# Gate and up products of two feed-forward networks by blocks: seven products for eight

## What was changed

In the fb_ stage a new function takes the place of ffn_stage. It cuts the gate and up products into 2 x 2 blocks: the weights of a chunk into gate and up by even and odd groups of the width, x by even and odd groups and by the two halves of the tokens. Seven products of blocks (each 4 x 3 matmuls of 264 columns) replace eight. The weights need four sums of blocks in each chunk, of which GpSimd makes one (a21 + a22) and VectorE three; x needs four sums for each network. Seven results are put together in PSUM and SBUF by ScalarE (one copy) and VectorE. The norm's factor is applied to gate ahead of the silu and, for up, to the result of the second product. The second product runs in two parts, each after 11 chunks, and its results are added to h in both, so gh and gl hold half of the inner width. The number of its matmuls is unchanged. The next stage's norm takes other PSUM banks. Code that the fences leave out rounds the pieces on ScalarE, loads them, and makes further residues in the same form.

```diff
...
+def blocked_ffn_stage(tag, at, n, parts, following):
+    G_AT, U_AT, S_AT, W_COLS = 0, 2 * 4 * P, 4 * 4 * P, 7 * 4 * P
+    B21, B22, B11, T1, T3, T2, T4 = range(7)
+    BANK = {1: 0, 6: 1, 4: 2, 2: 3, 5: 4, 7: 5, 3: 6}
+    NORM_BANK = 6
...
+                def first_sum(H, i, b, count, used):
+                    pool.wait_ge(landed[b], count)
+                    pool.wait_ge(split, used)
+                    _, _, a21, a22 = raw_parts(raw[:, b, :])
+                    pool.tensor_tensor(cols(ws[:, 0, :], P), a21, a22, ALU.add).then_inc(s1_on, 1)
...
+                WEIGHTS = {"a11": (G_AT, 2 * P), "a12": (G_AT + P, 2 * P), "s3": (U_AT, 2 * P),
+                           "a22": (U_AT + P, 2 * P), "s1": (S_AT, P), "s2": (S_AT + 4 * P, P),
+                           "s4": (S_AT + 8 * P, P)}
+                FACTORS = {1: ("a11", B11), 2: ("a12", B21), 3: ("s4", B22), 4: ("a22", T4), 5: ("s1", T1),
+                           6: ("s2", T2), 7: ("s3", T3)}
+                def part_of(m_, slot, m):
+                    w, x = FACTORS[m_]
+                    w_at, step = WEIGHTS[w]
+                    cs = slice(w_at + m * step, w_at + m * step + P)
+                    for n_, (wv, xv) in enumerate(((wh, xh), (wh, xl), (wl, xh))):
+                        last = pe.matmul(acc[:, BANK[m_], 0:HN], wv[:, slot, cs], xv[:, m, x, :],
+                                         start=m == 0 and n_ == 0, stop=m == 3 and n_ == 2)
+                    return last
+                def product(m_, slot):
+                    for m in range(4):
+                        last = part_of(m_, slot, m)
+                    return last
+                def first_chunk(p):
+                    H = 2 * p
+                    if p:
+                        pe.wait_ge(split, splits(H, 0, 4))
+                        pe.wait_ge(dn_h, KC * H)
+                    for m in range(3):
+                        pe.wait_ge(x_lo, 1 + 4 * p + m + 1)
+                        if p == 0:
+                            pe.wait_ge(split, 1 + m + 1)
+                        for m_ in (1, 2, 6, 5):
+                            part_of(m_, 0, m)
+                    pe.wait_ge(dn_h, 1 + KC * H)
+                    for m in range(3):
+                        part_of(7, 0, m)
+                    pe.wait_ge(x_lo, 1 + 4 * p + 4)
+                    if p == 0:
+                        pe.wait_ge(split, 1 + 4)
+                    part_of(1, 0, 3).then_inc(m1, 1)
+                    part_of(2, 0, 3)
+                    part_of(6, 0, 3).then_inc(m6, 1)
+                    part_of(5, 0, 3)
+                    part_of(7, 0, 3).then_inc(m7, 1)
+                    pe.wait_ge(sq_on, 1 + (KC - 1) * (p + 1))
+                    for q, ts in enumerate((lo_t, hi_t)):
+                        last = pe.matmul(acc[:, NORM_BANK + q, 0:HN], ones[:, :], ssum[:, ts], start=True,
+                                         stop=True)
+                    last.then_inc(summed, 1)
+                    product(4, 0).then_inc(m4, 1)
+                    pe.wait_ge(rooted, 1 + p + 1)
+                    product(3, 0).then_inc(m3, 1)
+                def chunk(H, i, s_):
+                    before = of(H, i) - 1
+                    pe.wait_ge(split, splits(H, i, 4))
+                    pe.wait_ge(m1_on, before)
+                    product(1, s_).then_inc(m1, 1)
+                    pe.wait_ge(gates_on, before)
+                    product(2, s_)
+                    pe.wait_ge(u_on, before)
+                    product(6, s_).then_inc(m6, 1)
+                    pe.wait_ge(ups_on, before)
+                    product(5, s_)
+                    pe.wait_ge(t_on, before)
+                    if isinstance(i, int):
+                        pe.wait_ge(dn_h, 1 + KC * H)
+                    product(7, s_).then_inc(m7, 1)
+                    pe.wait_ge(gated, before)
+                    product(3, s_).then_inc(m3, 1)
+                    product(4, s_).then_inc(m4, 1)
...
+                def square(p, k):
+                    act.wait_ge(sq_on, 1 + (KC - 1) * p + max(k - 1, 0))
+                    if k == 0:
+                        if p == 0:
+                            act.wait_ge(x_lo, 1 + 4)
+                        last = act.activation(ssum[:, :], h[:, k, at:at + n], ACT.Square)
+                    else:
+                        for piece, ts in sq_parts:
+                            last = act.activation(piece, h[:, k, at + ts.start:at + ts.stop], ACT.Square)
+                    last.then_inc(squared, 1)
...
+                def window(H, i, s_, count):
+                    act.wait_ge(m4, of(H, i) - 1)
+                    round_gate(1 - s_, count)
+                    copy_m1(H, i)
+                    round_g(H, i - 1)
+                    weights_of_chunk(H, i + 1, 1 - s_)
+                    silu(H, i)
...
+                def x_sums(p, m):
+                    g = gain[:, parts[p][1], 2 * m + 1:2 * m + 2]
+                    xt = sums_of_x(p)
+                    dve.drain()
+                    dve.wait_ge(xs_on, 1 + 4 * p + m + 1)
+                    dve.tensor_tensor(xt[:, 0, :], xs[:, hi_t], xs[:, lo_t], ALU.subtract)
+                    dve.scalar_tensor_tensor(xt[:, 1, :], h[:, 2 * m + 1, at + HN:at + n], g, xs[:, hi_t],
+                                             ALU.mult, ALU.subtract)
+                    dve.drain()
+                    dve.tensor_tensor(xt[:, 2, :], xt[:, 1, :], xs[:, lo_t], ALU.add)
+                    dve.drain()
+                    dve.scalar_tensor_tensor(xt[:, 3, :], h[:, 2 * m + 1, at:at + HN], g, xt[:, 2, :],
+                                             ALU.mult, ALU.subtract).then_inc(t_made, 1)
+                def x_rests(p, m):
+                    g = gain[:, parts[p][1], 2 * m + 1:2 * m + 2]
+                    dve.wait_ge(x_hi, 1 + 4 * p + m + 1)
+                    dve.tensor_tensor(xl[:, m, B11, :], xs[:, lo_t], xh[:, m, B11, :].bitcast(F32),
+                                      ALU.subtract).then_inc(xs_used, 1)
+                    dve.scalar_tensor_tensor(xl[:, m, B21:B22 + 1, :].rearrange("p a c -> p (a c)"),
+                                             h[:, 2 * m + 1, at:at + n], g,
+                                             xh[:, m, B21:B22 + 1, :].rearrange("p a c -> p (a c)").bitcast(F32),
+                                             ALU.mult, ALU.subtract)
+                    dve.wait_ge(t_hi, 1 + 4 * p + m + 1)
+                    dve.tensor_tensor(xl[:, m, T1:T4 + 1, :], sums_of_x(p), xh[:, m, T1:T4 + 1, :].bitcast(F32),
+                                      ALU.subtract).then_inc(x_lo, 1)
+                def add_square(p, k):
+                    if k == 0:
+                        return
+                    dve.wait_ge(squared, 1 + KC * p + k + 1)
+                    for piece, ts in sq_parts:
+                        last = dve.tensor_tensor(ssum[:, ts], ssum[:, ts], piece, ALU.add)
+                    last.then_inc(sq_on, 1)
+                    dve.drain()
+                def sums(b, count):
+                    dve.wait_ge(s1_on, count)
+                    a11, a12, a21, a22 = raw_parts(raw[:, b, :])
+                    s1, s2, s4 = (cols(ws[:, n_, :], P) for n_ in range(3))
+                    dve.tensor_tensor(s2, s1, a11, ALU.subtract).then_inc(w_sums, 1)
+                    dve.tensor_tensor(a21, a11, a21, ALU.subtract)
+                    dve.drain()
+                    dve.tensor_tensor(s4, a12, s2, ALU.subtract).then_inc(w_sums, 1)
+                def rest_gate(b, count):
+                    dve.wait_ge(rounded, count)
+                    dve.tensor_tensor(cols(wl[:, b, G_AT:U_AT], P), gate_cols(raw[:, b, :]),
+                                      cols(wh[:, b, G_AT:U_AT].bitcast(F32), P), ALU.subtract).then_inc(split, 1)
...
+                def add_u(H, j):
+                    dve.wait_ge(m1_on, of(H, j))
+                    dve.wait_ge(m6, of(H, j))
+                    dve.tensor_tensor(gate[:, hi_t], acc[:, BANK[6], 0:HN], gate[:, lo_t], ALU.add
+                                      ).then_inc(u_on, 1)
+                def add_t(H, j):
+                    dve.drain()
+                    dve.wait_ge(m7, of(H, j))
+                    dve.tensor_tensor(t_sum, acc[:, BANK[7], 0:HN], gate[:, hi_t], ALU.add).then_inc(t_on, 1)
+                    dve.drain()
+                    dve.tensor_tensor(cols(gate[:, :], HN), acc[:, GATE_BANKS, 0:HN], cols(gate[:, :], HN),
+                                      ALU.add).then_inc(gates_on, 1)
+                def add_last(H, j):
+                    dve.drain()
+                    dve.wait_ge(m3, of(H, j))
+                    dve.tensor_tensor(gate[:, hi_t], acc[:, BANK[3], 0:HN], gate[:, hi_t], ALU.add)
+                    dve.drain()
+                    dve.tensor_tensor(gate[:, :], gate[:, :], rstd[:, :], ALU.mult).then_inc(gated, 1)
+                def ups(H, j):
```

(62 more changed lines are left out.)

353 lines of the change are left out of this document (added).

## The computation

```python
def _rms_norm(x, g=None, eps=1e-6):
    return x * lax.rsqrt(jnp.mean(x * x, axis=-1, keepdims=True) + eps) * g

def _swiglu(x, wi, wo):
    a, b = jnp.split(x @ wi, 2, axis=-1)
    return (jax.nn.silu(a) * b) @ wo

# layer 0, end, and layer 1, start
h = h + 0.5 * _swiglu(_rms_norm(h, ln_ffn2[0]), ffn2_wi[0], ffn2_wo[0])
h = h + 0.5 * _swiglu(_rms_norm(h, ln_ffn1[1]), ffn1_wi[1], ffn1_wo[1])
```

## Where the time went without the edit

| quantity | value |
|---|---|
| time, median of 3 | 3590.64 us (3588.1 to 3594.0) |
| the profiled execution | 3589.41 us, span 3587.6 us |
| TensorE matmuls, busy share of the span | 97% |
| VectorE, ScalarE, GpSimd, busy share | 49%, 37%, 17% |
| granted clock of TensorE, mean | 0.986 of full speed |
| TensorE waiting for a residue of fb_ weights | 3.2 us, once |
| first and last matmul of the fb_ stage start | 737.8 us, 1514.2 us |

### Its profile

How to read it: one execution, slowest core, us unless ns; L and a number is a source line. 1 busy time by engine, 2 the same in 40 slices (tenths; PEclk the granted TensorE clock), 3 DMA queues, 4 the chain that set the end, 5 groups by cost and what they waited for, 6 DMA issues and landing times. The chain is left out here.

```text
span 3587.6 us, 51567 instructions
## 1 busy us (share of the span) xinstructions
PE 3472.8 (97%) x20402; PEld 2960.2 (83%) x20402; DVE 1758.1 (49%) x2512; ACT 1336.1 (37%) x1853; POOL 620.9 (17%) x671
## 2 busy tenths in 40 slices
PE   8999999899999999999999999999989999899998
PEld 7999977799999999954668888888866777778886
DVE  5443377554434443347835444543289543544433
ACT  4332367443323332134634432433231243334321
POOL 0000122200000000001117655520032322320000
PEclk9999999899999999999999999999999999999999
DMA  4422411022222222220013233322244421332222
GB/s 169 143 86 81 147 54 54 22 93 92 86 82 101 94 83 83 86 90 21 25 47 106 106 113 131 117 107 91 72 147 144 145 64 42 136 111 95 104 84 80
DMA packets 124082, 334.91 MB, mean 93 GB/s; under 512 B 15192, under 2 KB 58456, under 8 KB 107957
## 3 DMA queue, kind: packets, MB, share of 16 engines
q1 hardware_dynamic: 120884, 324.90, 26.3%
q0 software_dynamic: 3072, 8.39, 0.6%
HBM read 316.36 MB, written 25.40 MB: 95 GB/s over the span
## 5 line engine op out<-in xcount | busy, mean ns | idle before, releaser
L371 PE MATMUL acc<-fb_xh,fb_wh 128*128 128x264 f32 x1408 | 287.5, 285 | 3.2 <-DVE fb_wl L554 3.2
L371 PE MATMUL acc<-fb_xl,fb_wh 128*128 128x264 f32 x1408 | 288.0, 286 | 0.0
L371 PE MATMUL acc<-fb_xh,fb_wl 128*128 128x264 f32 x1408 | 287.8, 286 | 0.0
L371 PE MATMUL acc<-fd_xh,fd_wh 128*128 128x512 f32 x704 | 275.5, 391 | 3.2 <-DVE fd_wl L554 3.2
L371 PE MATMUL acc<-fd_xl,fd_wh 128*128 128x512 f32 x704 | 274.5, 390 | 0.0
L371 PE MATMUL acc<-fd_xh,fd_wl 128*128 128x512 f32 x704 | 274.5, 390 | 0.0
L446 ACT ACTIVATE fb_wh<-fb_raw 128x2048 fp32r<-128x2048 f32 (+1 forms) x74 | 124.7, 1686 | 284.7 <-PE acc L430 172.3
L371 PEld LDWEIGHTS acc<-fb_xh,fb_wh 128*128 128x128 f32 x1408 | 219.9, 189 | 3.6 <-DVE fb_wl L554 3.4
L371 PEld LDWEIGHTS acc<-fb_xl,fb_wh 128*128 128x128 f32 x1408 | 219.0, 189 | 0.0
L371 PEld LDWEIGHTS acc<-fb_xh,fb_wl 128*128 128x128 f32 x1408 | 219.0, 189 | 0.0
L549 DVE TENSOR_TENSOR fb_wl<-fb_raw,fb_wh 128x2048 fp32r<-128x2048 f32 (+1 forms) x74 | 148.3, 2004 | 142.1 <-ACT fb_wh L446 141.2
(11 more groups left out here) (567 smaller groups left out, 9139.9 us busy)
## 6 DMA issues: line engine op xcount, KB each, us to landing
fb_raw<-wi_dram SPq DMA_DIRECT2D x42, 1024.0 KB, 4.7
fd_raw<-wi_dram SPq DMA_DIRECT2D x42, 1024.0 KB, 4.8
fb_raw<-wo_dram SPq DMA_DIRECT2D x32, 704.0 KB, 4.0
fd_raw<-wo_dram SPq DMA_DIRECT2D x32, 704.0 KB, 4.0
fa_raw<-wi_dram SPq DMA_DIRECT2D x20, 1024.0 KB, 4.7
ff_raw<-wi_dram SPq DMA_DIRECT2D x20, 1024.0 KB, 4.7
fa_raw<-a_qkv_dram SPq DMA_DIRECT2D x24, 512.0 KB, 4.0
m_raw<-gate_w_dram SPq DMA_DIRECT2D x24, 512.0 KB, 3.4
```

Source lines behind the costliest of these rows:

```text
L371: last = pe.matmul(acc[:, up_base(p, b) + 2 * a + q, 0:w], x[:, k, a, :], part[:, k, t0:t0 + w], start=k == 0 and part is xh and x is wv, ...
```

## On the chip

Change in run time: +1.7%.

The kernel takes 3650.82 us (3649.2 to 3652.6) where it took 3589.95 in the runs beside it: +61 us, ratio 1.0166 [1.0151, 1.0182]. It is 1.7% slower, clear of the spread of the runs, as forecast, and inside the range.

The account below looks back on a forecast made before the run. The prediction took VectorE, not TensorE, to bound the changed chunks: windows +13 us, other chunks -12, first start +37, second start +12, in sum +50 us, so 3640 us, range 3608 to 3675.

Parts of the forecast that it names:

- The expected gain, 1.47 us a chunk: fb_ stage on TensorE: 12 of 96 matmuls fewer per chunk, 65 us over 44 chunks if TensorE stayed the limit.
- Windows of 12.1 us, +13 us: Steady chunks: 36 of them wait for VectorE's last residue and take 12.1 us instead of 11.75, +13 us.
- VectorE's own 11.7 us: VectorE in a window: 16 operations over 8,552 elements per partition, 11.4 us, about 11.7 with nine drains.
- wait of 0.4 us for product 7: VectorE in a window: some 0.4 us of waiting for product 7 before add_t; the window estimate is 12.1 us.
- The first start, +37 us: First network: serial VectorE work puts chunk 1 near 52 us after h is ready, instead of 15, +37 us.
- The second start, +12 us: Second network: the same tail of the start adds about 12 us.
- The other chunks, -12 us: Chunks outside the 36 windows: each saves the 1.47 us of its missing matmuls, -12 us.
- The other side, 3575 us: Rival: overlapping VectorE operations keep windows within TensorE's 10.3 us; 65 us saved less 50 of starts; faster 0.06.

## Looking back

### Why the prediction was right

The main cause of the slower time: VectorE, not TensorE, sets the pace of the blocked products, so 36 of the 44 chunks take 12.2 us in the mean where they took 11.8 although they have 84 matmuls for 96, and the starts of the two networks cost some 50 us more than they did. The 65 us that the missing matmuls would save are spent before they are earned. The term by term account:

- *The expected gain, 1.47 us a chunk.* Right as TensorE's part: 84 matmuls at 0.122 us are 10.3 us, and TensorE idles 1.53 us ahead of each chunk of the steady stretch.
- *Windows of 12.1 us, +13 us.* From one add_last to the next, the 36 steps between chunks 1 and 10 of the four halves (each network runs 11 chunks and a part of its second product, twice) take 440.2 us in all, 12.23 each, against 11.76 for a chunk before (chunks 1 to 21 of the first network in 247 us): +17 us. Of this +12 us are what the forecast meant: 32 of the steps take 12.05 us and the last of each half 12.4. The other 5 us are three steps of 13.4 to 13.8 us in which TensorE's clock was lowered (the last section has the rows); the forecast had no term for that.
- *VectorE's own 11.7 us.* The forecast put VectorE's operations alone at 11.7 us a window. With the up residue moved ahead of the wait for product 7, where VectorE doesn't wait, a window took 11.72 us in the mean. That the forecast met it so closely is in part luck. Its sum of durations gives 11.3 us, not 11.4, and a window has eight drains, not nine; eight gaps of 0.10 and eight overlaps of 0.08 make it 11.45, and 11.48 is what every second window took. The others took 12.0, with 0.58 us of idle at the loop's turn, which the forecast did not count. Its wait of 0.4 us for product 7 came without a working; measured it is some 0.33 in the mean. The Trainium skill, "VectorE: DVE Perf Modes", in "The TRN2 errata — SBUF-src ops pay a fixed extra latency per instruction", gives (N + 151)/0.96 ns for a float32 two-input operation, an estimate of 1,224 ns for 1,024 columns. The trace agrees, with 1,219.
- *What makes the window.* The prediction called it VectorE's work and added a small wait for product 7. It is a loop that runs through both engines: 7.64 us from a chunk's first matmul to the moment product 7, the fifth of the seven that TensorE makes, is there for VectorE, then 4.41 us on VectorE (two block sums, the residue of up, the last block sum and its product with the norm's factor, the last residue) before the next chunk can start. In the windows shown VectorE waits for neither ScalarE nor GpSimd. Shown by cuts of equal size: 1,024 columns of residue reduced to 64 ahead of that wait left the time at 3651.2 us, and behind it brought it to 3616.2; the residue of up moved whole from behind the wait to ahead of it brought it to 3638.3 with nothing left out.
- *But the slack is thin.* With GpSimd's sum made on VectorE instead, ahead of the wait (0.76 us with its drain), the kernel took 3680.5 us, +30. Where TensorE has its full clock the windows then take 12.5 us in the mean, and VectorE doesn't wait in them: about +15 us over the 36. Some 6 us more are further windows in which TensorE's clock was lowered, nine where it was three, and the rest lies outside the windows. Both limits lie close together, the loop at 12.05 us and VectorE's own work at 11.7; a change has to be judged against both, and against TensorE's clock.
- *The first start, +37 us.* h was ready at 735.3 us and chunk 1 began at 752.4 before; 733.5 and 785.2 after: 17.1 against 51.7, +35. The forecast's 52 was right; its 15 was 17.1, since chunk 0 took 14.5 us before, with some of its matmuls 0.22 us apart. Of the parts, each of four pairs took the 6.5 us estimated, the reciprocal 3.45, and each of seven squares 1.58 us where 1.9 was estimated. With the first network's squares and both reciprocals cut to 16 columns the kernel took 3637.7 us, -13, so these steps are in series with everything else.
- *The second start, +12 us.* Between the last down product of the first network and chunk 1 of the second VectorE makes the weights of chunk 0, the last pair of x, the reciprocal, the block sums. Measured from add_last to add_last the step into its chunk 0 takes 87.6 us, where into the second half of a network it takes 74.8, and the next step 13.7 where it takes 11.05; together that adds about 15 us.
- *The other chunks, -12 us.* About -7: one chunk at each half's end saves its 1.47 us, and the step behind chunk 0 of the two second halves 0.7 (11.05 us against 11.76).

The sum of these is +60 us (17 + 35 + 15 - 7) where +50 was forecast and +61 measured; chunk 1 of the first network, some 1.2 us longer with TensorE's clock lowered, stands in none of the terms. The 10 us that the forecast missed are spread over the terms: 4 in the windows, 3 at the second start, 5 in the other chunks, less 2 at the first start. That the starts alone eat the gain is shown apart from the account: with three of the four residues of weights cut to 64 columns the windows fall to 10.6 us, and the kernel takes 3595.4 us, not the 3525 of a change without costs at its starts. From 3595 less 3526 (3591 - 65) and less 11 us (36 windows, 0.3 us above TensorE's pace) come about 58 us for the starts and the ends of the halves.

- *The other side, 3575 us.* This rival needed windows within TensorE's 10.3 us through overlap of VectorE's operations. Only independent neighbours overlap, by 0.08 us, as before; eight of the sixteen operations of a window are followed by a drain.

What stays open: the two counts of the starts (50 and 58) differ by about 8 us. About 5 of them are the last step of each half, which stays at 12.0 us with the residues cut where the others fall to 10.6; the rest is not put down to single steps.

### What to carry to other kernels

Before trading matmuls for sums of blocks, add up the element passes that the sums, their rounding and their residues need on the engine that makes them, and compare with the matmul time that is left, not with the time of before: here 11.7 us of VectorE stood against 10.3 us of TensorE. Then follow the loop through both engines: put what the next stage needs behind a late product as early as it can go, since only the work between that product and the release counts, until the engine itself is full. Work that needs a whole input (sums and residues of x, squares) costs its full length at each start, since TensorE has nothing else to do there.

### What was not expected of the hardware

In the first start TensorE is granted 0.66 of its full speed in the mean, from 734 to 786 us. Bursts of 3.0 us stand there between waits of 3.5 us, and in them matmuls follow each other in 0.22 us, at the lower of the two levels of the clock (1.2 GHz), where it is 0.122 us at the higher (2.4 GHz). Behind the start most chunks are granted the full clock, idle gaps of 1.53 us in every 12 us notwithstanding. Columns: stretch, length, busy time (instructions) of PE, PEld, DVE, ACT and POOL, granted clock, DMA share, GB/s.

```profile
734.00:786.00 52.00, 21.24 (x91) 19.61 (x92) 43.88 (x85) 28.21 (x52) 3.45 (x2) 0.66 0.17 56
786.00:905.00 119.00, 105.23 (x837) 103.37 (x836) 102.13 (x152) 47.61 (x67) 10.34 (x8) 0.99 0.25 89
```

Chunk 1, the first behind the start, still has a dozen matmuls 0.22 us apart, is granted 0.89, and takes 13.3 us to the next chunk instead of 12.05, in both networks. So do three later chunks, from 993.3, 1217.0 and 1401.5 us: they are granted 0.87 to 0.89 and take 13.4 to 13.6 us, and ahead of them TensorE had idled 3.1, 1.75 and 3.0 us. What makes the clock fall in one window and not in the next stays open. Before, the stage was granted 0.99 from 734 to 1000 us.

GpSimd's sum and VectorE's operations get in each other's way in a few places. In the steady windows the sum takes 1.29 us and runs beside VectorE's sums that read PSUM. At the starts of halves it meets residues, which read SBUF twice; first GpSimd, then VectorE (the first fence is GpSimd's):

```profile
975.79 2.21 POOL L817 TENSOR_TENSOR fb_ws<-fb_raw 128x512 f32<-128x512 f32 x1 [4.91 <-DVE fb_wl L1166]
```

```profile
975.63 1.22 DVE L1171 TENSOR_TENSOR fb_wl<-fb_raw,fb_wh 128x1024 fp32r<-128x1024 f32 x1
976.77 1.78 DVE L1178 TENSOR_TENSOR fb_wl<-fb_ws,fb_wh 128x512 fp32r<-128x512 f32 x1
```

GpSimd's sum takes 2.21 us behind one residue, and the next residue 1.78 where 0.68 is usual. With the sum on VectorE that is gone (maximum 685 ns). The Trainium skill, "SBUF — State Buffer", in "Who interferes with whom", says that a VectorE instruction with two inputs in SBUF contends with a GpSimd instruction that reads SBUF, that the ports they share are an exclusive lock, and that the order of issue decides which of them blocks. This trace agrees: the sum is 0.92 us longer behind a residue, and the next residue 1.10 us longer behind the sum. Seven operations of VectorE in the stage are 0.4 to 1.1 us longer than usual beside a sum of GpSimd, 6 us in all, so this explains little of the 61 us.
